# An unused narrow fp32 product ahead of FFN phases and projection chunks in a TensorE-bound two-block model kernel

## The chip, the cores and the metric

One core of a Trainium2 chip runs the whole program. The metric is device time in microseconds, the median of three runs.

## The reference

Two blocks follow each other on one sequence of 256 tokens and 1024 features, all in fp32. The first has two layers, each of them FFN, mixer (a gated linear recurrence, HGRN2, in layer 0; attention over a shared latent, MLA, in layer 1), FFN and a gated embedding. The second has two layers of a hybrid attention mixer. Cut to what the change touches:

```python
def _swiglu(h, w_in, w_out):
    gate, up = jnp.split(h @ w_in, 2, axis=-1)       # 1024 -> 2 * 2816
    return (jax.nn.silu(gate) * up) @ w_out          # 2816 -> 1024

def first_block(...):
    for li in range(2):
        x = x + 0.5 * _swiglu(_rmsnorm(x, g[0]), ffn_w_in[li, 0], ffn_w_out[li, 0])
        x = x + mixer(_rmsnorm(x, g[1]))             # projections, recurrence or attention, w_out
        x = x + 0.5 * _swiglu(_rmsnorm(x, g[2]), ffn_w_in[li, 1], ffn_w_out[li, 1])
        gate = jax.nn.sigmoid(_rmsnorm(x, g[3]) @ ple_w_gate[li])
        x = x + gate * (p[li] @ ple_w_in[li])

def second_block(...):
    for l in range(2):
        h = rmsnorm(x, g_pre[l]) * (1.0 + scale) + shift
        x = x + gate * rmsnorm(hybrid_mixer(h, w_in[l], w_out[l], ...), g_post[l])
```

## The kernel before

Activations lie with features on the 128 partitions and the 256 tokens along the free axis. Weights come from HBM in chunks of 1 MB (128 x 2048 fp32), are split by ScalarE (`w_hi`) and VectorE (`w_lo`) into two parts in fp32r, and every product of a 128 x 128 weight tile with 256 tokens is made of three matmuls, low times high, high times low and high times high (`three`, L1124 to L1126), summed in PSUM. An FFN (`ffn`) computes gate and up of a pair of hidden tiles at a time, the first pair ahead of a loop and ten in the loop, and then the output product over eleven chunks in four PSUM banks. The projections run chunk by chunk through `columns`, each into a PSUM bank of its own. TensorE's program is in order; it waits by semaphores for the split weights (`lo_ready`) and for the PSUM bank to be read (`take`). One transpose of the identity, with an unused result, already stands ahead of the output phase of the third FFN (`in_step`).

Of the kernel before, what the change touches and what calls it, by code (L numbers as in the profile page):

```python
# [24 lines left out]
P = 128  # L25
# [3 lines left out]
KD = D // P  # L29
# [103 lines left out]
def build(nc, io, known):  # L133

    at = {}
    first, n_chunks = chunk_table()
# [48 lines left out]
    ones = fixed("ones", [P, P])  # L185
# [916 lines left out]
    def _(pe):  # L1102
# [4 lines left out]
        def take(b):  # L1107

            if b in release:
                pe.wait_ge(*when(release[b]))  # L1110
# [4 lines left out]
            for _ in range(n):  # L1115
                mm(bank[7][:, 0:T], ones[:, :], const[:, 0:T], start=True, stop=True)

        def in_step(b):

            nc.tensor.transpose(bank[b][:, 0:P], ident, ident)  # L1120

        def three(out, lhs, rhs, start, stop, skip=False):

# [51 lines left out]
                last.then_inc(*did(pe_groups, ("modsum", f)))  # L1175
                release[b] = ("mod", f)

        def columns(c, b, xs, waits, name, tiles=2, kd=KD, width=256, mods_of=None):

            take(b)  # L1180
            by_halves = waits is None and (kd, width) == (KD, 256)
            if not by_halves:
                pe.wait_ge(lo_ready, 2 * (c + 1))
            w = split(c, (kd, width))
            if waits is not None:
                last = as_they_come(b, w, waits, xs)
            else:
                for n in range(tiles):
                    for k in range(kd):
                        if by_halves and n == 0 and k % (KD // 2) == 0:  # L1190
                            pe.wait_ge(lo_ready, 2 * c + 1 + k // (KD // 2))
                        last = three(bank[b][:, n * T:(n + 1) * T], [a[:, k, n * P:(n + 1) * P] for a in w],
                                     [a[:, k, :] for a in xs], k == 0, k == kd - 1)
                        if mods_of is not None and kd * n + k < kd * tiles - 1:
                            mod_sums(*mods_of, kd * n + k, kd * tiles - 1)
            last.then_inc(*did(pe_groups, name))
            at[("chunk", c)] = at[name]
# [14 lines left out]
        xs = (xh, xl)  # L1212

        def xwait(nu):
            return lambda k: ("xl", nu, k)

        def ffn(f, nu, s, aside=None, before_out=None):
            c = first[f"in{f}"]
            n0 = PAIRS * f
            for b in range(4):  # L1220
                take(b)

            def half(c, b, waits, it=None):
                w = split(c, (KD, 256))
                if waits and f == 0:
                    return as_they_come(b, w, xwait(nu), xs, c)
                pe.wait_ge(lo_ready, 2 * (c + 1) + (0 if it is None else 8 * it))
                if waits:
                    return as_they_come(b, w, xwait(nu))
                for n in range(2):  # L1230
                    for k in range(KD):
                        last = three(bank[b][:, n * T:(n + 1) * T], [a[:, k, n * P:(n + 1) * P] for a in w],
                                     [a[:, k, :] for a in xs], k == 0, k == KD - 1)
                return last

            half(c, 0, True).then_inc(*did(pe_groups, ("gate", f)))
            at[("chunk", c)] = at[("gate", f)]
            half(c + 1, 1, False).then_inc(*did(pe_groups, ("up", f)))
            at[("chunk", c + 1)] = at[("up", f)]
            if f == 0:  # L1240
                aside()
            if s is not None:
                sums(s)
            if f and aside is not None:
                aside()
            with pe.Fori(0, (PAIRS - 1) // 2) as it:
                for j in range(2):
                    p = 1 + j
                    b = 2 * (p % 2)
                    pe.wait_ge(gate_scaled, n0 + p + 2 * it)  # L1250
                    half(c + 2 + 2 * j, b, False, it).then_inc(*did(pe_groups))
                    pe.wait_ge(up_scaled, n0 + p + 2 * it)
                    half(c + 3 + 2 * j, b + 1, False, it).then_inc(*did(pe_groups))
            start = did.count["pe_groups"] - 4
            for n in range(2 * (PAIRS - 1)):
                at[("chunk", c + 2 + n)] = ("pe_groups", start + 1 + n)
            did.skip(pe_groups, 2 * (PAIRS - 1) - 4)
            for b in range(2):
                release[b], release[2 + b] = ("ffn_" + "gu"[b], f, PAIRS - 1), ("ffn_" + "gu"[b], f, PAIRS - 2)
            if before_out is not None:  # L1260
                before_out()
            c = first[f"out{f}"]
            for b in range(4, 8):
                take(b)
            if f == 2:
                in_step(4)

            def rows(c, q, it=None, only=None):
                pe.wait_ge(lo_ready, 2 * (c + 1) + (0 if it is None else 8 * it))
                pe.wait_ge(hidden_lo, n0 + q + 1 + (0 if it is None else 4 * it))  # L1270
                w = split(c, (2, D))
                for n in range(KD):
                    for k in range(2):
                        kk = 2 * q + k if it is None else bass.ds(2 * q + k + 8 * it, 1)
                        xk = [a[:, kk, :] if it is None else a[:, kk, :].rearrange("p a n -> p (a n)") for a in (hh, hl)]
                        last = three(bank[4 + n // 2][:, (n % 2) * T:(n % 2 + 1) * T], [a[:, k, n * P:(n + 1) * P] for a in w],
                                     xk, it is None and q == 0 and n % 2 == 0 and k == 0, q == PAIRS - 1 and k == 1, True)
                    if q == PAIRS - 1 and n % 2:
                        last.then_inc(*did(pe_groups, ("ffn_out", f, n // 2)))
                return last  # L1280

            for q in range(2):
                rows(c + q, q).then_inc(*did(pe_groups, ("chunk", c + q)))
            with pe.Fori(0, 2) as it:
                for q in range(4):
                    rows(c + 2 + q, 2 + q, it).then_inc(*did(pe_groups))
            start = at[("chunk", c + 1)][1]
            for n in range(8):
                at[("chunk", c + 2 + n)] = ("pe_groups", start + 1 + n)
            did.skip(pe_groups, 4)  # L1290
            rows(c + PAIRS - 1, PAIRS - 1)
            at[("chunk", c + PAIRS - 1)] = at[("ffn_out", f, 3)]
            for m in range(4):
                release[4 + m] = ("x", {0: 1, 1: 3, 2: 5, 3: 7}[f], m)
# [36 lines left out]

        c0 = first["hgrn"]
        for j in range(4):
            columns(c0 + j, 4 + j, xs, xwait(1) if j == 0 else None, ("pf", j))
            release[4 + j] = ("f", j)
            if j == 1:
                sums(1)
        for j in range(4):
            columns(c0 + 4 + j, 4 + j, xs, None, ("pq", j), mods_of=(0, 2) if j == 3 else None)
            release[4 + j] = ("q", j)  # L1340

        pe.wait_ge(*when(("rs", 1)))
# [70 lines left out]
        columns(c0 + 15, 0, xs, None, ("pg", 3))  # L1413
        release[0] = ("g", 3)
        for j in range(4):
            columns(first["aout"] + j, 4 + j, (hg_oh, hg_ol), (lambda k: ("ol", k // 2)) if j == 0 else None, ("aout", j))
            release[4 + j] = ("x", 2, j)

        def embedding(l):
# [11 lines left out]
        def ple(l, nu, v, s):  # L1431
            c = first[f"ple{l}"]
            pe.wait_ge(lo_ready, 2 * (c + 1))
            pe.wait_ge(*when(("ptl", l)))
            w = split(c, (2, D))
            for m in range(4):
                take(m)
                for n in (2 * m, 2 * m + 1):
                    for k in range(2):
                        last = three(bank[m][:, (n % 2) * T:(n % 2 + 1) * T], [a[:, k, n * P:(n + 1) * P] for a in w],  # L1440
                                     [pth[:, k, :], ptl[:, k, :]], k == 0, k == 1)
                last.then_inc(*did(pe_groups, ("pp", l, m)))
                release[m] = ("ppc", l, m)
            at[("chunk", c)] = at[("pp", l, 3)]
            for j in range(4):
                columns(c + 1 + j, 4 + j, xs, xwait(nu) if j == 0 else None, ("pgate", l, j), mods_of=(1, 2) if (l, j) == (0, 2) else None)
                release[4 + j] = ("pg", l, j)
                if j == 1:
                    sums(s)
# [206 lines left out]
        for l in range(2):  # L1656
# [12 lines left out]
            def project(n, name, j):  # L1669
                c, b = c0 + n, n % 8  # L1670
                key = ("win", l, n)
                if name in ("qm", "km", "qn", "zm", "zn"):
                    columns(c, b, xs, xwait(nu) if n == 0 else None, key, mods_of=(3, 7) if (l, n) == (0, 3) else None)
                    release[b] = ("z", l, n) if name[0] == "z" else ("proj", l, n)
                elif name in ("vm", "vsvw"):
                    tokens(c, b, xs, key, slice(0, 256))
# [955 lines left out]
```

## Time and profile before

| | before |
|---|---|
| time, median of 3 runs | 1508.96 us (1507.06 to 1516.01) |
| profiled execution, its own time | 1513.55 us |
| span of the profile | 1511.7 us |
| TensorE matmul busy | 1469.8 us (97%), 12390 instructions |
| VectorE busy | 1084.8 us (72%) |
| ScalarE busy | 765.7 us (51%) |
| share of the chain that ended last | PE 81%, DVE 11%, ACT 5%, DMA 2% |
| L1124, L1125, L1126 in that chain | 24% each |

Matmuls are pipelined, so one that is listed with 0.28 us may be followed by the next after 0.12 us; the distance between two starts is the step, and the number of matmuls in a stretch gives its mean.

### The profile page before, as it was taken

Reading aid. Unit: us, or ns where it says so; the run is one execution under the profiler, and the core shown is the slowest. Engines: PE = TensorE matmul, PEld = TensorE weight load, DVE = VectorE, ACT = ScalarE, POOL = GpSimd, SP = SyncE. Lnnn points to the kernel's source line nnn. Section 1 sums busy time; section 2 is a strip of 40 time slices with the busy share of each in tenths; the row PEclk is TensorE's granted clock in tenths of the full one; section 3 lists DMA queues with packets and bytes.
Section 4 is the critical chain, followed back from the end, with each engine's and each line's share of the span. In section 5 each row is a group of like instructions: output and inputs, shape, how many; then the busy total and the mean of one; then the engine's idle time right before and its main releaser. Section 6 shows DMA issues by size and latency. Waiting matters only on the chain.

```text
span 1511.7 us, 31082 instructions
## 1 busy us (share of the span) xinstructions
PE 1469.8 (97%) x12390; PEld 1415.9 (94%) x12390; DVE 1084.8 (72%) x1573; ACT 765.7 (51%) x1154; POOL 170.9 (11%) x218
## 2 busy tenths in 40 slices
PE   6999999999999999999999999999999999999998
PEld 6999999989999999999998989999998997889968
DVE  5887567987797668877667665797568767486592
ACT  5554356556564347644445264564446437454382
POOL 1110010821241110100010000211100100010000
PEclk9999999999999999999999999999999999999999
DMA  6886755234787655776555235597653853047400
GB/s 207 253 257 219 251 162 168 66 102 142 232 278 248 217 163 177 239 240 219 191 181 160 86 112 168 179 291 238 209 167 112 277 146 113 1 135 229 143 1 29
DMA packets 219068, 264.86 MB, mean 175 GB/s; under 512 B 22269, under 2 KB 196317, under 8 KB 218973
## 3 DMA queue, kind: packets, MB, share of 16 engines
q1 hardware_dynamic: 209000, 234.64, 49.9%
q0 software_dynamic: 8960, 27.37, 5.2%
q8 instruction: 68, 1.11, 0.3%
q10 hardware_dynamic: 1013, 1.52, 0.3%
q14 instruction: 27, 0.22, 0.0%
HBM read 262.44 MB, written 1.05 MB: 174 GB/s over the span
## 4 chain that ended last, share of the span: by engine, by line
PE 81%; DVE 11%; ACT 5%; DMA 2%; issue 1%; POOL 0%; DVEq 0%; SPq 0%; ACTq 0%
PE twin L1124 24%; PE twin L1126 24%; PE twin L1125 24%; DVE w_lo L1874 3%; PE twin L1553 1%; PE twin L1794 1%; PE twin L1756 1%; ACT w_hi L700 1%; DVE hg_s L2110 1%; DVE rs L1903 1%; PE twin L1567 1%; PE twin L1565 1%; DVE hg_f L2092 1%; PE twin L1138 1%; DVE sq L2092 1%
## 5 line engine op out<-in xcount | busy, mean ns | idle before, releaser
L700 ACT ACTIVATE w_hi<-w_raw 128x1024 fp32r<-128x1024 f32 (+1 forms) x452 | 454.4, 1038 | 422.6 <-PE twin L1126 269.5
L1124 PE MATMUL twin<-xh,w_lo 128*128 128x256 f32 x2312 | 656.6, 284 | 11.7 <-DVE w_lo L1874 6.3
L1874 DVE TENSOR_TENSOR w_lo<-w_raw,w_hi 128x1024 fp32r<-128x1024 f32 (+1 forms) x452 | 547.3, 1247 | 148.3 <-ACT w_hi L700 147.6
L1125 PE MATMUL twin<-xl,w_hi 128*128 128x256 f32 x2312 | 646.3, 280 | 0.0
L1126 PE MATMUL twin<-xh,w_hi 128*128 128x256 f32 x2312 | 646.2, 280 | 0.0
L1124 PEld LDWEIGHTS twin<-xh,w_lo 128*128 128x128 f32 x2312 | 436.6, 189 | 16.6 <-issue 7.3
L1125 PEld LDWEIGHTS twin<-xl,w_hi 128*128 128x128 f32 x2312 | 436.7, 189 | 1.6 <-issue 1.2
L1126 PEld LDWEIGHTS twin<-xh,w_hi 128*128 128x128 f32 x2312 | 434.9, 188 | 0.2
L1124 PE MATMUL twin<-hh,w_lo 128*128 (+1 forms) x704 | 195.7, 278 | 0.0
L1125 PE MATMUL twin<-hl,w_hi 128*128 (+1 forms) x704 | 195.4, 278 | 0.0
L1126 PE MATMUL twin<-hh,w_hi 128*128 (+1 forms) x704 | 195.4, 278 | 0.0
L1124 PEld LDWEIGHTS twin<-hh,w_lo 128*128 128x128 f32 x704 | 133.0, 189 | 0.1
L1125 PEld LDWEIGHTS twin<-hl,w_hi 128*128 128x128 f32 x704 | 132.2, 188 | 0.0
L1126 PEld LDWEIGHTS twin<-hh,w_hi 128*128 128x128 f32 x704 | 132.2, 188 | 0.0
L555 POOL DMA_DIRECT2D mod_raw<-in_w_ada x128 | 68.8, 541 | 515.6 <-DVE mod_acc L1923 395.0
L1923 DVE SCALAR_TENSOR_TENSOR mod_acc<-mod_raw,csf,mod_acc 128x384 f32<-128x384 f32 x112 | 64.9, 618 | 36.1 <-DMA mod_raw<-in_w_ada 36.1
L634 POOL TENSOR_TENSOR sq<-sq 128x1024 f32<-128x1024 f32 x7 | 16.8, 2407 | 396.7 <-ACT sq L730 396.7
L706 ACT ACTIVATE xh<-X,col 128x256 fp32r<-128x256 f32 x72 | 32.4, 501 | 51.5 <-DVE X L1897 27.8
L1950 DVE TENSOR_TENSOR gate_t<-twin,rs 128x512 f32<-128x512 f32 x44 | 30.2, 687 | 24.0 <-PE twin L1126 23.8
L1961 DVE TENSOR_TENSOR up_t<-twin,rs 128x512 f32<-128x512 f32 x44 | 30.2, 687 | 21.8 <-PE twin L1126 21.8
L1124 PE MATMUL twin<-w_hi,xl 128*128 128x256 f32 x160 | 45.5, 284 | 0.0
L1125 PE MATMUL twin<-w_lo,xh 128*128 128x256 f32 x160 | 44.9, 280 | 0.0
(382 smaller groups left out, 1986.6 us busy)
## 6 DMA issues: line engine op xcount, KB each, us to landing
w_raw<-in_ffn_w_in SPq DMA_DIRECT2D x176, 512.0 KB, 4.8
w_raw<-in_ffn_w_out SPq DMA_DIRECT2D x88, 512.0 KB, 4.3
w_raw<-in_w_in SPq DMA_DIRECT2D x52, 512.0 KB, 4.7
mod_raw<-in_w_ada POOLq DMA_DIRECT2D x128, 192.0 KB, 4.4
w_raw<-in_a_w_in SPq DMA_DIRECT2D x32, 512.0 KB, 4.4
w_raw<-in_ple_w_gate SPq DMA_DIRECT2D x16, 512.0 KB, 4.5
w_raw<-in_b_w_out SPq DMA_DIRECT2D x16, 512.0 KB, 3.6
w_raw<-in_w_out SPq DMA_DIRECT2D x16, 512.0 KB, 4.5
```

The costliest lines, as they stand in the source:

```text
L555: pool.dma_start(mod_raw[:, n % 2, :], io["w_ada_2"][l][P * k:P * (k + 1), col:col + MOD_COLS]).then_inc(sem[f"mod_landed{n % 2}"], 16)
L634: G.tensor_tensor(sq[:, 0:4, :], sq[:, 0:4, :], sq[:, 4:8, :], ALU.add).then_inc(*did(pool_steps))
L700: A(w_hi[:, c % NSLOT, cols], w_raw[:, c % NRAW, cols], ACT.Copy).then_inc(*did(hi_ready))
L706: A(xh[:, k, :], X[:, k, :], ACT.Copy, scale=gain(k)).then_inc(*did(act_steps, ("xh", nu, k)))
L1124: mm(out, lhs[1], rhs[0], start=start, stop=False, skip_group_check=skip)
L1125: mm(out, lhs[0], rhs[1], start=False, stop=False, skip_group_check=skip)
L1126: return mm(out, lhs[0], rhs[0], start=False, stop=stop, skip_group_check=skip)
L1874: V.tensor_tensor(w_lo[:, c % NSLOT, cols], w_raw[:, c % NRAW, cols], f32(w_hi[:, c % NSLOT, cols]), ALU.subtract).then_inc(*did(lo_ready))
L1923: V.scalar_tensor_tensor(acc, raw, cs, acc, ALU.mult, ALU.add).then_inc(sem["mod_steps"], 1)
L1950: V.tensor_tensor(gate_t[:, p % 2, :, :], two(bank[b][:, :]), rep(rs[:, :], 2), ALU.mult).then_inc(*did(gate_scaled))
L1961: V.tensor_tensor(up_t[:, p % 2, :, :], two(bank[b + 1][:, :]), rep(rs[:, :], 2), ALU.mult).then_inc(*did(up_scaled))
L2092: V.tensor_tensor(halves[0][:, :, 1, :], halves[0][:, :, 1, :], halves[2][:, :, 1, :], ALU.mult).then_inc(*did(dve_steps, ("factors", n, h ...
```

## The change

A helper `narrow(b)` takes the place of `in_step(b)`. It issues one fp32 matmul with 32 columns of `ones` as weights and the 128 columns of the identity as the moving operand, into 32 partitions of the bank that the next product writes anyway; its result is overwritten. It is called ahead of the first gate product of every FFN but the first, ahead of the loop and ahead of the output phase of all four FFNs, and ahead of some chunks in `columns`: two of the HGRN2 projections, two of its output product, two of each embedding gate, and three in each layer of the second block (of n in 0, 2, 4, 6 the chunk 4 isn't computed by `columns`). That is 25 products, with the one transpose gone.

```diff
-        def in_step(b):
-
-            nc.tensor.transpose(bank[b][:, 0:P], ident, ident)
+        def narrow(b):
+
+            mm(bank[b][0:32, 0:P], ones[:, 0:32], ident, start=True, stop=True)
...
-        def columns(c, b, xs, waits, name, tiles=2, kd=KD, width=256, mods_of=None):
+        def columns(c, b, xs, waits, name, tiles=2, kd=KD, width=256, mods_of=None, first_of=False):
 
             take(b)
+            if first_of:
+                narrow(b)
...
+            if f:
+                narrow(0)
             half(c, 0, True).then_inc(*did(pe_groups, ("gate", f)))
...
             if f and aside is not None:
                 aside()
+            narrow(2)
             with pe.Fori(0, (PAIRS - 1) // 2) as it:
...
             for b in range(4, 8):
                 take(b)
-            if f == 2:
-                in_step(4)
...
+            narrow(4)
             for q in range(2):
                 rows(c + q, q).then_inc(*did(pe_groups, ("chunk", c + q)))
...
         for j in range(4):
-            columns(c0 + j, 4 + j, xs, xwait(1) if j == 0 else None, ("pf", j))
+            columns(c0 + j, 4 + j, xs, xwait(1) if j == 0 else None, ("pf", j), first_of=j == 2)
...
-            columns(c0 + 4 + j, 4 + j, xs, None, ("pq", j), mods_of=(0, 2) if j == 3 else None)
+            columns(c0 + 4 + j, 4 + j, xs, None, ("pq", j), mods_of=(0, 2) if j == 3 else None, first_of=j == 0)
...
(in the same way: first_of=j < 2 for "aout", j in (0, 2) for "pgate", n in (0, 2, 4, 6) for "win")
```

## Rows read from the trace of the kernel before

**Rows 1.** Windows of L1126: stretch, length, PE busy (triples), weight loads, clock, DMA share, GB/s.

```profile
50.00:200.00 150.00, 119.41 (x425) 79.71 (x425) 1.00 0.75 243
400.00:550.00 150.00, 121.35 (x440) 82.47 (x440) 1.00 0.75 240
600.00:700.00 100.00, 79.59 (x284) 53.13 (x283) 1.00 0.75 239
725.00:775.00 50.00, 40.64 (x148) 27.61 (x148) 1.00 0.65 212
975.00:1150.00 175.00, 141.09 (x511) 95.86 (x511) 1.00 0.72 230
```

**Rows 2.** Timeline of TensorE: start, duration, line; around the transpose, then a place without one.

```profile
719.55 0.59 PE L1475 MATMUL twin<-kr,const 128*128 128x256 f32 x2
719.99 0.27 PE L1120 MATMUL twin<-const 128*128 128x128 f32 x1
720.01 0.37 PE L1124 MATMUL twin<-hh,w_lo 128*128 128x256 f32 x1
720.22 0.28 PE L1125 MATMUL twin<-hl,w_hi 128*128 128x256 f32 x1
...
829.43 0.59 PE L1520 MATMUL twin<-qraw,const 128*128 128x256 f32 x2
829.67 0.47 PE L1124 MATMUL twin<-cqh,w_lo 128*128 128x256 f32 x1
829.98 0.28 PE L1125 MATMUL twin<-cql,w_hi 128*128 128x256 f32 x1
```

More of the change, by code:

```diff
@@ L1415, in _ @@
         for j in range(4):
-            columns(first["aout"] + j, 4 + j, (hg_oh, hg_ol), (lambda k: ("ol", k // 2)) if j == 0 else None, ("aout", j))
+            columns(first["aout"] + j, 4 + j, (hg_oh, hg_ol), (lambda k: ("ol", k // 2)) if j == 0 else None, ("aout", j), first_of=j < 2)
             release[4 + j] = ("x", 2, j)
@@ L1445, in ple @@
             for j in range(4):
-                columns(c + 1 + j, 4 + j, xs, xwait(nu) if j == 0 else None, ("pgate", l, j), mods_of=(1, 2) if (l, j) == (0, 2) else None)
+                columns(c + 1 + j, 4 + j, xs, xwait(nu) if j == 0 else None, ("pgate", l, j), mods_of=(1, 2) if (l, j) == (0, 2) else None, first_of=j in (0, 2))
                 release[4 + j] = ("pg", l, j)
@@ L1672, in project @@
                 if name in ("qm", "km", "qn", "zm", "zn"):
-                    columns(c, b, xs, xwait(nu) if n == 0 else None, key, mods_of=(3, 7) if (l, n) == (0, 3) else None)
+                    columns(c, b, xs, xwait(nu) if n == 0 else None, key, mods_of=(3, 7) if (l, n) == (0, 3) else None, first_of=n in (0, 2, 4, 6))
                     release[b] = ("z", l, n) if name[0] == "z" else ("proj", l, n)
```

## The prediction

> TensorE bounds the kernel where the change acts: the page has it busy 97% of the span, and the chain of waits is 81% TensorE, nearly all of it the three product lines (L1124 to L1126) back to back at full clock. So what counts is the step at which matmuls of 256 moving columns follow each other. [rows 1] show two steps at the same clock: in the first FFN (50 to 200 us) 425 triples in 150 us, 0.353 us a triple, and 0.352 in the third FFN's input phase (600 to 700), but 0.341, 0.338 and 0.342 in the second FFN, the third's output phase and the fourth FFN. Data isn't late in either; DMA moves about as much in both.
>
> The third FFN shows one switch: behind the one fp32 transpose of 128 moving columns (L1120) the step is 0.11 to 0.12 us where it was 0.117 before, and it stays so [rows 1, 2]. The new product is fp32 with 128 moving columns as well, so I expect it to act like that transpose and to hold through a loop. Slow triples behind a new product: about 496 of the first FFN, 96 of the f and q projections, 320 of the third FFN's loop; 912 times about 0.0135 us is 12.3 us off the path. Other projections may add 1 us.
>
> The cost: from the first of two fp32 products to the second matmul behind them it takes 0.67 us with the transpose between (719.55 to 720.22) and 0.55 us without one (829.43 to 829.98) [rows 2], so I take 0.12 us as an estimate for each of 24 net new ones, 2.9 us. Net about 10 us.
>
> The strongest way to the other side: the step depends on an accident of timing, and the new product throws the about 1,000 fast triples of the second and fourth FFN into the slow step while it mends nothing; 13.5 us and 2.9 us on top give 1525 us.
>
> I predict 1499 us, 8 times in 10 between 1491 and 1511; faster by over 1% 0.27, within 1% 0.66, slower by over 1% 0.07.

## The result and the profile after

The change made the kernel slower by half a per cent, where about 10 us less had been forecast.

| | before | after |
|---|---|---|
| time, median of 6 runs each | 1508.41 us (1506.35 to 1516.01) | 1515.91 us (1512.23 to 1522.36) |
| ratio, 95% interval | | 1.0051 [1.0029, 1.0072] |
| profiled execution, its own time | 1513.55 us | 1515.58 us |
| span of the profile | 1511.7 us | 1513.8 us |

The profiled execution of before is one of the slower ones of its kernel, so the two spans stand 2 us apart where the medians stand 7.5 us apart. The second traces, below, show what differs between executions.

From the page of the kernel after, busy time by engine, and shares of the chain that ended last:

```profile
PE 1474.6 (97%) x12439; PEld 1412.6 (93%) x12439; DVE 1085.4 (72%) x1573; ACT 765.3 (51%) x1154; POOL 170.8 (11%) x218
...
PE 83%; DVE 10%; ACT 4%; DMA 2%; issue 1%; POOL 0%; DVEq 0%; SPq 0%; ACTq 0%
```

There are 49 matmul records more: each of the 25 fp32 products is run in two passes, and the one transpose is gone. The next view gives the new line's matmuls and weight loads in the kernel after: duration shortest/median/longest in ns, first and last start, form.

```profile
L1120 PEld LDWEIGHTS twin<-const,ones x50: 106/106/109, 31.5 to 1379.6; 128*32 128x32 f32 x50
L1120 PE MATMUL twin<-const,ones x50: 269/273/297, 31.5 to 1379.7; 128*32 128x128 f32 x50
```

The windows of L1126 after, with columns as in [rows 1] and the stretches set to the stages as they lie now: first FFN's loop and output phase, second FFN's loop and output phase, third FFN's loop and output phase, fourth FFN's loop and output phase.

```profile
50.00:140.00 90.00, 73.04 (x266) 49.73 (x265) 1.00 0.80 256
150.00:200.00 50.00, 40.59 (x148) 27.61 (x148) 1.00 0.72 241
400.00:480.00 80.00, 64.96 (x236) 44.15 (x236) 1.00 0.82 267
490.00:545.00 55.00, 43.75 (x156) 29.21 (x156) 1.00 0.64 207
610.00:710.00 100.00, 81.18 (x295) 55.18 (x294) 1.00 0.76 243
725.00:775.00 50.00, 39.80 (x142) 26.48 (x143) 1.00 0.63 211
960.00:1060.00 100.00, 81.18 (x295) 55.18 (x295) 1.00 0.77 246
1070.00:1120.00 50.00, 40.59 (x148) 27.61 (x148) 1.00 0.66 213
```

The same two steps are there as in [rows 1], at the same granted clock of 1.00: 0.338 or 0.339 us a triple by these counts, and 0.352 or 0.353. (A window also counts a triple that it cuts. From start to start over a whole stretch, the steps are 113.3 and 117.8 ns a matmul; the expectations below have the first as 113.4.) But they are dealt out anew. The first FFN and the third FFN's loop are fast now; the output phases of the second and third FFN, fast before, are slow.

What a product costs is seen in two timelines of TensorE after, at the seam (the place where one stage follows another) between the first FFN's loop and its output phase: matmuls first, weight loads second (start, duration, line).

```profile
140.50 0.28 PE L1125 MATMUL twin<-xl,w_hi 128*128 128x256 f32 x1
140.61 0.28 PE L1126 MATMUL twin<-xh,w_hi 128*128 128x256 f32 x1
140.81 0.41 PE L1120 MATMUL twin<-const,ones 128*32 128x128 f32 x2
141.15 0.39 PE L1124 MATMUL twin<-hh,w_lo 128*128 128x256 f32 x1
141.37 0.28 PE L1125 MATMUL twin<-hl,w_hi 128*128 128x256 f32 x1
...
141.84 0.28 PE L1126 MATMUL twin<-hh,w_hi 128*128 128x256 f32 x1
```

```profile
140.50 0.19 PEld L1126 LDWEIGHTS twin<-xh,w_hi 128*128 128x128 f32 x1
140.81 0.14 PEld L1120 LDWEIGHTS twin<-const,ones 128*32 128x32 f32 x2
141.15 0.19 PEld L1124 LDWEIGHTS twin<-hh,w_lo 128*128 128x128 f32 x1 [0.20 <-issue]
141.26 0.19 PEld L1125 LDWEIGHTS twin<-hl,w_hi 128*128 128x128 f32 x1
```

A load of 128 columns starts right behind the start of the matmul ahead of it. The load for 32 columns starts 0.20 us after the start of the last matmul (140.61 to 140.81), and the next load of 128 columns waits until 141.15, with 0.20 us of idle time that no semaphore accounts for. From 140.61 to the sixth product matmul at 141.84 it takes 1.23 us, where six fast steps take 0.68: the place costs 0.55 us. Of the 25 places where the product was added, 4 stand at a wait of TensorE; at the other 21 it runs on both sides. In this way 13 of the 21 give 0.52 to 0.56 us. The other 8 stand behind an fp32 product of 256 columns, whose own step is about 0.1 us longer; they give 0.64 to 0.66. Some seams held TensorE up in the kernel before already. With that taken off (the same reading at the same seams, mean of two traces of before), the 21 places add 0.35 to 0.56 us each, 10.9 us in all, and 9.8 of them lie behind the first FFN.

### The profile page after: what moved, and what is told of

Same layout as the page of the kernel before. It is cut to its first block, busy times and chain, and to the rows that moved or that the text cites. A ratio compares the mean times of both kernels' runs of the same rounds, so it can differ in the third digit from the quotient of the medians.

```text
span 1513.8 us, 31171 instructions
## 1 busy us (share of the span) xinstructions
PE 1474.6 (97%) x12439; PEld 1412.6 (93%) x12439; DVE 1085.4 (72%) x1573; ACT 765.3 (51%) x1154; POOL 170.8 (11%) x218
## 4 chain that ended last, share of the span: by engine, by line
PE 83%; DVE 10%; ACT 4%; DMA 2%; issue 1%; POOL 0%; DVEq 0%; SPq 0%; ACTq 0%
PE twin L1124 25%; PE twin L1125 24%; PE twin L1126 24%; DVE w_lo L1878 3%; PE twin L1557 1%; PE twin L1798 1%; PE twin L1760 1%; DVE hg_s L2114 1%; ACT w_hi L700 1%; DMA w_raw<-in_ffn_w_in 1%; PE twin L1571 1%; PE twin L1569 1%; PE twin L1138 1%; DVE hg_f L2096 1%; DVE rs L1907 1%
## 5 line engine op out<-in xcount | busy, mean ns | idle before, releaser
L1126 PE MATMUL twin<-xh,w_hi 128*128 128x256 f32 x2312 | 641.4, 277 | 0.0
L1126 PEld LDWEIGHTS twin<-xh,w_hi 128*128 128x128 f32 x2312 | 433.5, 187 | 0.2
L1126 PE MATMUL twin<-hh,w_hi 128*128 (+1 forms) x704 | 196.1, 279 | 0.0
L1126 PEld LDWEIGHTS twin<-hh,w_hi 128*128 128x128 f32 x704 | 132.1, 188 | 0.0
L1126 PE MATMUL twin<-w_hi,xh 128*128 128x256 f32 x160 | 45.3, 283 | 0.0
```

The source lines that it names most:

```text
L1126: return mm(out, lhs[0], rhs[0], start=False, stop=stop, skip_group_check=skip)
```

## Experiments

The first four kernels shared one chip and its runs of the kernel before, the last two another. The kernel before has a median of 1515.17 us on the first (19 runs) and 1508.91 us on the second (17 runs), so only ratios are carried across.

**wide: the product with 128 weight columns.**

```diff
-            mm(bank[b][0:32, 0:P], ones[:, 0:32], ident, start=True, stop=True)
+            mm(bank[b][:, 0:P], ones[:, :], ident, start=True, stop=True)
```

> The added product gets 128 weight columns in place of 32; everything else as in the changed kernel. Theory A (the width makes the cost): in the trace of the changed kernel the weights of the 32-column product start loading 206 ns after the matmul before it and those of the next product 200 ns after its second pass, where a load of 128 columns starts 2 to 4 ns after the matmul ahead of it; a place in a running stream costs 0.55 us. With 128 columns the loads should overlap again and a place should cost about 0.22 us, two passes of about 0.11 us; about 21 places in a running stream give 7 us less than the changed kernel, 1509 us, no difference from before. Theory B (the loss comes from output phases that the product throws into the slow step, or from fp32 between fp32r products at any width): places cost 0.5 us still, or the same phases are slow, and the time stays near 1516 us.

Measured: 1513.31 us, ratio to before 0.9995 [0.9972, 1.0017]. Timelines of this kernel at the same seam, matmuls and then weight loads:

```profile
144.46 0.28 PE L1126 MATMUL twin<-xh,w_hi 128*128 128x256 f32 x1
144.57 0.39 PE L1120 MATMUL twin<-const,ones 128*128 128x128 f32 x2
144.72 0.36 PE L1124 MATMUL twin<-hh,w_lo 128*128 128x256 f32 x1
144.92 0.28 PE L1125 MATMUL twin<-hl,w_hi 128*128 128x256 f32 x1
145.04 0.28 PE L1126 MATMUL twin<-hh,w_hi 128*128 128x256 f32 x1
145.15 0.28 PE L1124 MATMUL twin<-hh,w_lo 128*128 128x256 f32 x1
145.27 0.28 PE L1125 MATMUL twin<-hl,w_hi 128*128 128x256 f32 x1
```

```profile
144.34 0.19 PEld L1126 LDWEIGHTS twin<-xh,w_hi 128*128 128x128 f32 x1
144.46 0.31 PEld L1120 LDWEIGHTS twin<-const,ones 128*128 128x128 f32 x2
144.69 0.19 PEld L1124 LDWEIGHTS twin<-hh,w_lo 128*128 128x128 f32 x1
```

The loads overlap: each starts within 4 ns of the start of the matmul ahead. From 144.46 to the fifth product matmul at 145.27 it takes 0.81 us, five slow steps take 0.59, so this place costs 0.22 us; in places with fast steps it is 0.24. The loss is gone with the width, though slow steps are not: in this trace the first FFN and the output phases of the third and fourth FFN run at 117.8 ns. Behind the first FFN this trace takes 1306.93 us. Two traces of the kernel before take 1304.89 and 1303.56 there, three of the changed kernel 1312.67 to 1314.54. Theory A holds. The changed width is at once that of the weights and that of the result in PSUM (128 partitions in place of 32); the two can't be told apart here. Seam by seam the 21 places still add 4.5 us, where the upper bound of the interval is 2.6 us over before; what takes up the rest wasn't followed.

**ffn_only: no product ahead of projection chunks.**

```diff
-            if first_of:
-                narrow(b)
```

> The 14 products ahead of projection chunks are left out, the 11 of the FFNs stay. Theory A (each product in a running stream costs 0.55 us): 11 of the 14 stand in a running stream by the trace, so 6 us less than the changed kernel, about 1510 us, if the steps behind them stay as they are; the FFN places keep their 0.55 us. Theory B (the loss comes from the output phases of the second and third FFN, which run at 117.8 ns a matmul in the changed kernel): those places stay, so the time stays near 1516 us.

Measured: 1513.35 us, ratio 0.9996 [0.9973, 1.0018], against 1.0051 for the full change. By the two ratios it is about 8 us less than the changed kernel, where theory A expected 6; the intervals are too wide to make anything of the difference. So the number of places counts. The products ahead of the output phases stayed, and the third FFN's output phase is slow in this trace too (62.30 us), in a kernel that is no slower than before, which speaks against theory B. (The steps moved besides: the second FFN's loop is slow, 116.05 us with a wait of 2.57 us for split weights in it, and its output phase fast. This one trace is only 3.2 us shorter behind the first FFN than those of the changed kernel.)

**before_again and after_again: the two kernels once more, for second traces.** No edit.

> The kernel before, once more, for a second trace. Its profiled execution took 1513.55 us against a median of 1508.4. Theory A (which step a stretch falls into differs from execution to execution): this trace shows the first FFN, 1583 matmuls that took 117.8 ns a step in the first trace, at 113.4 ns, which is 7 us, in a time near 1507 us; other stretches may differ too. Theory B (the step is fixed by the program): every long stretch has the step it had, and the 5 us lie elsewhere.

> The changed kernel, once more, for a second trace. Theory A (the step behind the product is fixed by what stands before it): output phases of the second and third FFN at 117.8 ns and all four FFN loops at 113.4 ns, as in the first trace. Theory B (it is drawn anew in each execution): some of these eight stretches have changed their step. The cost of a place, 0.55 us in a running stream, should be the same in either.

Measured: 1505.28 us and 1522.07 us in single executions. The first FFN's loop in the second trace of before, and under it that of the kernel after:

```profile
50.00:130.00 80.00, 64.96 (x236) 44.12 (x235) 1.00 0.81 261
```

```profile
50.00:130.00 80.00, 63.58 (x228) 42.57 (x227) 1.00 0.79 252
```

By these counts the loop ran at 0.339 us a triple in the second execution of before, where the first had 0.353 [rows 1], and at 0.351 in the second execution of after, where the first had 0.338. So this loop takes either step in either kernel; with the product ahead of it, too. The other long stretches kept their steps between the two traces of each kernel: the third FFN's loop slow before and fast after, the output phases of the second and third FFN fast before and slow after. Theory A holds for before; for after, A holds for seven of the eight stretches and B for the first loop.

**after_timed: the changed kernel, timed again.** No edit.

> The changed kernel against the kernel before, timed again, in more rounds. Two traces of each so far differ by 9.4 us in everything behind the first FFN (1266 to 1268 us before, 1275 to 1277 us changed), and the first FFN's loop took either step in either kernel. Theory A (the places cost more than the steps give back): the ratio is 1.004 to 1.007 again, and the medians stand 6 to 10 us apart, whatever the first FFN's loop draws. Theory B (the first comparison caught the kernel before in lucky draws of that loop, which is worth 6 us): the ratio falls to 1.000 to 1.002.

Measured: 1516.3 us against 1508.91, ratio 1.0051 [1.0031, 1.0070]. The slowdown isn't a matter of lucky draws. A third trace came with it; now five traces stand beside each other, stage by stage (us from the first product matmul of a stage to that of the next):

| stage | before, 2 traces | after, 3 traces |
|---|---|---|
| first FFN, loop | 113.25, 109.00 | 109.35, 113.60, 109.35 |
| first FFN, output | 62.19, 59.84 | 59.97, 59.96, 59.97 |
| second FFN, loop | 110.26, 109.75 | 110.24, 109.90, 113.85 |
| second FFN, output | 59.95, 59.95 | 62.29, 62.29, 59.97 |
| third FFN, loop | 114.39, 114.39 | 110.65, 110.65, 110.65 |
| third FFN, output | 59.94, 59.94 | 62.30, 62.30, 62.30 |
| fourth FFN, loop | 109.36, 109.38 | 109.79, 109.79, 109.79 |
| fourth FFN, output | 59.95, 59.94 | 59.96, 59.96, 59.96 |
| all behind the first FFN | 1304.89, 1303.56 | 1312.67, 1314.54, 1313.05 |

The place ahead of a loop lies outside its row, the one ahead of the output phase at the end of the loop's row. The fourth FFN shows a place alone: its steps are fast before and after, its loop's row is 0.4 us longer, and its output phase, with no place within, takes the same time. The last row holds the change: 9.2 us more behind the first FFN on average, and at least 7.8 between any two traces.

**out_undone: no product ahead of the output phases of the second and third FFN, the third's transpose put back.**

```diff
-            narrow(4)
+            if f in (0, 3):
+                narrow(4)
+            elif f == 2:
+                nc.tensor.transpose(bank[4][:, 0:P], ident, ident)
```

> The changed kernel without the new product ahead of the output phases of the second and third FFN; the third has its one transpose back, the other 23 products stay. Theory A (the steps are part of it, and the one behind these two places is slow because of the product): both output phases run at 113.4 ns a matmul again, 528 matmuls times 4.4 ns twice, 4.6 us less, and two places less give 0.8 us more: 5 to 5.5 us under the changed kernel, ratio to before near 1.002. Theory B (the two phases were slow for another reason, and only places cost): about 1 us less than the changed kernel, ratio 1.004 to 1.006, and the traces show 117.8 ns there still.

Measured: 1512.75 us, ratio 1.0026 [1.0007, 1.0045]. The two output phases in this trace:

```profile
495.00:545.00 50.00, 40.59 (x148) 27.61 (x148) 1.00 0.63 205
...
730.00:775.00 45.00, 35.74 (x129) 23.96 (x128) 1.00 0.57 194
```

The second FFN's output phase is fast again (0.338 us a triple). The third's is slow (0.349, with 129 triples in 45 us), behind the very transpose after which it was fast in the kernel before. So neither theory holds whole: about 2.3 us came back in one phase, and about 0.9 us with two places fewer, but the other phase is slow for another reason. One thing that differs there from the kernel before is the loop ahead, which ran at the slow step before and runs at the fast one here. The eight traces of all these kernels agree on it: in each, the third FFN's output phase took the step that its loop did not have, with the transpose, the 32-column or the 128-column product between them.

## Why the prediction was wrong

The main cause of the slowdown is the price of the added product itself. In a running stream of matmuls one product with 32 weight columns holds TensorE up for about 0.55 us: its weights don't load under the matmul ahead, and the weights after it don't load under it. There are 25 places in the program where the product was added, 21 of them in a running stream. Against the same seams of the kernel before, these 21 add 0.35 to 0.56 us each and 10.9 us in all, 9.8 of them behind the first FFN. There the traces of the changed kernel are 9.2 us longer on average, and the whole took 1.0051 times the kernel before. With the same product in the same places but 128 weight columns, a place in the plain stream cost 0.22 to 0.24 us, the stretch behind the first FFN was 6.5 us shorter than in the changed kernel, and the whole took 0.9995 [0.9972, 1.0017] times the kernel before. Why a load of 32 columns isn't overlapped stays open.

The prediction failed in two of its terms. It forecast a gain of 12.3 us from faster matmuls, of which nothing was left in the sum, and it put the price of the places at 2.9 us in place of 10.9. The missing gain is the larger part of the miss and turned the sign: had it come, the kernel would have been faster by 1 to 2 us even at the full price; without it, the kernel would have been slower by some 3 us even at the price forecast.

- **What bounds the kernel: right.** TensorE is busy 97% before and after, and most of what the places hold up its stream shows in the end time (9.2 us, of the 9.8 and 0.8 us of slower matmuls counted below).
- **The cost of a place, 0.12 us: wrong.** It was read from a transpose with 128 weight columns and carried over to a product with 32. The two have the same moving columns, but the transpose's weights load beneath the fp32 matmul before it. The weight loads in the kernel before:

```profile
719.34 0.41 PEld L1475 LDWEIGHTS twin<-kr,const 128*128 128x128 f32 x2
719.77 0.14 PEld L1120 LDWEIGHTS twin<-const 128*128 128x128 f32 x1
719.99 0.19 PEld L1124 LDWEIGHTS twin<-hh,w_lo 128*128 128x128 f32 x1
```

  The fp32 product ahead (L1475) starts its second pass at 719.77; the transpose's load (L1120) starts there too, and its matmul at 719.99. The loads of the 32-column product start about 205 ns after the start of a matmul of the stream, and the next loads 200 ns after the start of its second pass. The product is also run in two passes where the transpose is one. The page "TensorE: Matmul & The Clock Gate" of the Trainium skill, in its Part 2, says that weight loads are pulled ahead of matmuls in flight when the row groups don't conflict or the load goes to the background weight buffer. The trace shows loads of 128 columns that start early (2 to 4 ns behind the start of the matmul ahead), and none for these 32. In the same part, under "LDWEIGHTS (loading the stationary operand)", the Trainium skill has a load's time grow with its columns, by 1/1.2 ns each. The trace agrees with the growth: 106 ns for 32 columns and 188 for 128, 82 ns for 96 columns more. So the narrow load is shorter, and still dearer.
- **The two steps (from one matmul's start to the next), 113.3 and 117.8 ns, and what they cost: right.** The third FFN's loop went from 114.39 to 110.65 us with a place of its own counted in.
- **The first FFN as a gain of about 500 triples (sets of three matmuls): wrong.** The forecast took one trace for the kernel's behaviour. A second trace of the kernel before has that whole FFN fast without any change (1505.28 us in that execution), and one of three traces of the changed kernel has its loop slow with the product ahead of it (1522.07 us). The output phase there was fast behind the product in all three.
- **The product acts like the transpose, to the fast step: wrong as a rule.** It was drawn from one switch. The third FFN's output phase is slow in all three traces of the changed kernel, the second FFN's in two of three, 2.3 us each. With the old transpose put back there, the third's stayed slow. In all eight traces at hand, of five kernels, the third FFN's output phase took the step that its loop did not have, whichever instruction stood between. So the transpose in the kernel before did not set the fast step: with a fast loop ahead, a slow output phase followed it.
- **The strongest way to the other side, fast stretches thrown into the slow step: true in part.** It named the second and fourth FFN as lost, 1525 us in all. The fourth FFN kept its step, and the second lost its output phase in two traces and most of its loop in the third. Counted over all product matmuls behind the first FFN, those with a step of 116 to 120 ns are 3264 and 3310 before and 3302, 3401 and 3690 after: on average 177 more, times 4.4 ns is 0.8 us. Gains and losses of the steps cancel there, and the price of the places is left. A dearer product was not among the ways to be wrong that the prediction named.

What decides the step behind a place stays open. It is not the product's form alone, not the transpose alone, and in the first FFN not the program alone. The step also changes where no product stands: the second FFN's loop turned slow behind a wait for split weights in one trace of the changed kernel (0.37 us) and, with 128 weight columns in the added product, stayed fast behind a longer one in the same place (1.02 us). Of the 9.8 us of places and 0.8 us of slow steps behind the first FFN, 1.4 us don't show in the 9.2; later waits may have taken them up, which wasn't followed.

## What to carry to other kernels

Cost a small TensorE instruction by what it does to the weight loads on both sides, from a timeline of loads and matmuls together; an instruction with fewer weight columns isn't cheaper for it, and here it cost more than twice the full-width one. Before a stretch of one trace is booked as a gain, take a second trace of the same kernel: a rate that differs between two executions of one program, as 113.3 and 117.8 ns do in the first FFN, can't be booked as a gain of what is put ahead of it. A trick that helped in one place (one transpose, one switch) needs a test in the company of the new code before it is copied to 25.

## What the runs showed of the hardware that was not expected

- A dense stream of 128 x 128 weight loads and matmuls of 256 moving columns has two steps, 113.3 and 117.8 ns, at a granted clock of 1.00 in both. A stretch can keep its step for over a thousand matmuls: nearly all 1488 of the first FFN's loop and output phase, in the first trace of the kernel before.
- One program can fall into either step: the first FFN's loop took 113.25 and 109.00 us in two executions of the same kernel.
- One fp32 product with 128 moving columns in that stream costs 0.55 us with 32 weight columns and 0.22 to 0.24 us with 128.
- At one seam, with fp32 products and a transpose or an added product between, the step of the stream turned into the other one in all eight traces: a slow loop was followed by a fast output phase, and a fast one by a slow one.
